# Three feed-forward layers: token tiles held still, paired gate and up columns moving, and a new order of the work of a unit

## The chip, the cores and the metric

The kernel runs on one core of one Trainium2 chip. The metric is the device time of one execution in microseconds. The core's engines work side by side, each on its own list of instructions in order: TensorE (PE) multiplies matrices into PSUM banks 0 to 7, VectorE (DVE), ScalarE (ACT) and GpSimd (POOL) do elementwise work, and SyncE (SP) issues most of the DMA transfers. Engines and transfers wait for one another through semaphores.

## The reference

Two transformer blocks on 256 tokens of width 1024 in float32. Cut to the feed-forward layers, which the change touches, and to what is computed beside them:

```python
def swiglu_ffn(x, w_in, w_out):
    gate, up = jnp.split(x @ w_in, 2, axis=-1)
    return (jax.nn.silu(gate) * up) @ w_out
# first block (D_FF = 2816)
x = x + 0.5 * swiglu_ffn(rms_norm(x, norm_ffn1), ffn1_w_in, ffn1_w_out)      # ffn1
x = x + token_mixer(rms_norm(x, norm_mix), ...)
x = x + 0.5 * swiglu_ffn(rms_norm(x, norm_ffn2), ffn2_w_in, ffn2_w_out)      # ffn2
x = rms_norm(x, norm_final)
# second block, two layers; mod is needed only here
mod = silu(c) @ w_ada[i] + b_ada[i]     # shifts, scales and gates, 6 x 1024 of each layer
x = x + g_a * neighborhood_attention(modulate(x, sh_a, sc_a), ...)
x = x + g_f * swiglu(modulate(x, sh_f, sc_f), ffn_w_gu, ffn_w_down)          # ffn3 (2816)
x = x + g_a * mla(...);  x = x + g_f * moe(...)   # 8 experts, 2 per token
```

## The kernel before, in words

All weights are float32 and are read once. The kernel splits every value into a high part, which the format fp32r holds, and a low part, the rest; a product (`product`, L340 to L346) is three matmuls: high by high (L344), and the two mixed ones (L345, L346). A chunk of weights is 1 MB, 128 partitions of 2048 numbers. There are three slots for chunks, each with one raw buffer, one high and one low buffer. `load` (L258, on SP, its DMA at L261) brings a chunk into the raw buffer as soon as `low` has done with the chunk before it; `high` (L263, on ACT, at L267) copies it, when it has landed and TensorE has done with the slot; `low` (L269, on DVE, at L271) subtracts. In a trace the buffers are sb_raw, sb_whi and sb_wlo; in the lists of order below each has the number of its slot.

The helper `ffn` (L656) writes one feed-forward layer in 11 units of 256 hidden channels. A unit j has three chunks, here called A (256 gate columns), B (256 up columns) and C (the 256 rows of the output weight). In ffn1 their slots are 0, 1 and 2. For A and B the weights are stationary (128x128) and the 256 tokens move, 48 matmuls a chunk (`p_in`); the result stands channel by token in bank 4 (gate) or 5 (up). ACT takes silu of the gate (`a_silu`), DVE multiplies by the up half into `h` (`v_mult`, L717), ACT copies the high part hhi (`a_hhi`, L697), DVE subtracts for the low part hlo (`v_hlo`, L709). `p_down` (C of the unit before) then has h stationary and 512 columns of C moving, 24 matmuls, accumulated over the units in banks 0 to 3. TensorE's order is A(j), down(j-1), B(j).

Beside this, the layers carry the work for `mod`: 32 pieces of 1.5 MB, one with each unit of ffn1 and ffn2 and with 10 units of ffn3. SP loads piece j into the single buffer `ada_raw` (`sp_ada`, L691) when the sums of the piece before are done (semaphore `ada_summed`); DVE multiplies its three 128x1024 tiles by the condition and sums them (`v_ada`, L732), waiting for the landing (`ada_landed`) before the first. In ffn2 SP also loads the attention's bias, one piece each in units 1, 3, 5 and 7 (L2019), just ahead of the mod piece, and GpSimd adds a window to it (L2031). In the first unit of ffn1 GpSimd's queue loads the constants (`sb_cst`) when the first mod piece is summed.

The second block's MoE has its own code with 56 units; it holds gathered tokens still, moves 512 paired columns, and turns its h by transposes on TensorE (L2448). The change does not touch it.

Of the kernel before, what the change touches and what calls it, by code (L numbers as in the profile page):

```python
# [163 lines left out]
def build_program(nc, a, out):  # L164
# [3 lines left out]
    with stack:  # L168
# [487 lines left out]
        def ffn(w, n, ada_first, ada_n, parts, following, ada_after=None, weight=None, rolled=False, prelude=None, halved=None,  # L656
                also=None, paired=False, ada_row=None):
# [95 lines left out]
            def p_in(e, j, s, dst, free_sem):  # L753
                if paired:
                    return p_pair(e, j, s, int(s == B_))
                e.wait_ge(s_lo[s], b0[s] + j + 2)
                if not isinstance(j, int) or u0 + j > 0:
                    e.wait_ge(free_sem, u0 + j)
                for m in range(CW // P):
                    for k in range(KT):  # L760
                        l = product(e, dst[:, m * T:(m + 1) * T], wtile(s, k * CW + m * P),
                                    (xhi[:, k, :], xlo[:, k, :]), k == 0, k == KT - 1)
                l.then_inc(s_used[s], 1)

            def p_first(e):

                if halved is None:
                    e.wait_ge(s_lo[A_], b0[A_] + 2)
                else:
                    e.wait_ge(halved, 1)  # L770
                if u0 > 0:
                    e.wait_ge(s_silu, u0)
                for k in range(KT):
                    if halved is not None and k == KT // 2:
                        e.wait_ge(s_lo[A_], b0[A_] + 2)
                    e.wait_ge(*parts[k])
                    for m in range(CW // P):
                        l = product(e, GATE[:, m * T:(m + 1) * T], wtile(A_, k * CW + m * P),
                                    (xhi[:, k, :], xlo[:, k, :]), k == 0 and m == 0, k == KT - 1, skip=True)
                l.then_inc(s_used[A_], 1)  # L780

            def p_down(e, j, s, nth, last=False):
# [55 lines left out]
            def sp_ffn(e):  # L838
# [12 lines left out]
                load(e, C_, b0[C_] + 1, w[1, 2])  # L851
# [3 lines left out]
                load(e, B_, b0[B_] + n - 1, w[n - 1, 1])  # L855
# [7 lines left out]
            def act_ffn(e):  # L863
# [18 lines left out]
            def dve_ffn(e):  # L882
                low(e, C_, b0[C_])
                low(e, A_, b0[A_] + 1)
                if has_ada(0):
# [9 lines left out]
                v_mult(e, n - 1)  # L895
# [6 lines left out]
            def pe_ffn(e):  # L902
                if paired:
                    p_pair(e, 0, A_, 0, parts)
                    p_pair(e, 0, B_, 1, parts)
                else:
                    p_first(e)
                    p_in(e, 0, B_, UP, s_mult)
# [282 lines left out]
        with ExitStack() as ctx:  # L1191
# [3 lines left out]
            def dense():  # L1195
# [7 lines left out]
                acc = ffn(a["moe"], EXPERTS * EXPERT_UNITS, 0, 0, parts, [], rolled=True, paired=True, weight=lambda j: (  # L1203
# [1611 lines left out]
```

## Time and profile before

| | |
|---|---|
| time, median of 3 runs | 1563.16 us (1560.55 to 1565.8) |
| the profiled execution's own time | 1566.01 us |
| its span in the trace | 1564.2 us |
| mean granted TensorE clock | 0.991 of full speed |
| TensorE busy | 1521.2 us (97% of the span) |
| VectorE busy | 1156.8 us (74%) |
| ScalarE busy | 870.3 us (56%) |
| GpSimd busy | 84.4 us (5%) |
| read from memory | 386.31 MB |

The span is the profiled stretch on the chip; the time of that execution is 1.8 us longer. A busy share is an average over stages with different limits, so the stage that a change touches has to be looked at by itself.

### The profile page before, as it was taken

To read this page: it belongs to the slowest core of one execution; us is meant where nothing else is said; L and a number is where in the kernel's file an instruction comes from. 1 tells how busy PE (TensorE), PEld (TensorE's weight loads), DVE (VectorE), ACT (ScalarE), POOL (GpSimd) and SP (SyncE) were. 2 spreads that over 40 slices of the span, in tenths; PEclk is the share of its full clock that TensorE was granted. 3 is DMA by queue.
4 is the path that set the end of the run, shared out by engine and by line. 5 is a ranking of instruction groups with operands and counts; after the bars stand their busy time and mean duration, and the time that the engine had idled before them with its cause. 6 is when DMAs were issued, how large, how long until landed. Compare 5 with 4: busy or idle time off the path is not lost.

```text
span 1564.2 us, 24358 instructions
## 1 busy us (share of the span) xinstructions
PE 1521.2 (97%) x10164; PEld 1329.2 (85%) x10164; DVE 1156.8 (74%) x1318; ACT 870.3 (56%) x1031; POOL 84.4 (5%) x90
## 2 busy tenths in 40 slices
PE   7999999999999999999999999999999999999998
PEld 7999979987999999968999986788888888888886
DVE  5766759775777776456767654579989888998996
ACT  6344457553443355365443435577777777777774
POOL 0100003220122200000000001000000000000000
PEclk9999999999999999999999999999999999999999
DMA  8877734223687774326877720459999998988983
GB/s 340 316 297 277 264 115 139 79 78 107 260 313 310 307 266 159 111 109 240 325 283 271 255 85 1 157 199 378 345 345 332 343 360 314 381 336 309 374 331 136
DMA packets 56800, 389.00 MB, mean 249 GB/s; under 512 B 10144, under 2 KB 10480, under 8 KB 12784
## 3 DMA queue, kind: packets, MB, share of 16 engines
q1 hardware_dynamic: 55280, 378.79, 65.2%
q0 software_dynamic: 1408, 8.60, 1.4%
q8 instruction: 83, 1.36, 0.3%
q14 instruction: 29, 0.24, 0.0%
HBM read 386.31 MB, written 1.06 MB: 248 GB/s over the span
## 4 chain that ended last, share of the span: by engine, by line
PE 89%; DVE 5%; ACT 3%; DMA 1%; issue 1%; DVEq 0%; ACTq 0%
PE bank L344 25%; PE bank L345 25%; PE bank L346 25%; PE bank L1329 4%; PE bank L1900 2%; DMA sb_ada_raw<-in_ada 1%; PE bank L2138 1%; PE bank L2100 1%; PE bank L589 1%; PE bank L2448 1%; DVE sb_wlo L271 1%; PE bank L2482 1%; PE bank L1956 1%; PE bank L1931 1%; DVE sb_ada_raw L732 1%
## 5 line engine op out<-in xcount | busy, mean ns | idle before, releaser
L271 DVE TENSOR_TENSOR sb_wlo<-sb_raw,sb_whi 128x2048 fp32r<-128x2048 f32 x135 | 312.1, 2313 | 163.1 <-ACT sb_whi L267 163.1
L344 PE MATMUL bank<-sb_xhi,sb_whi 128*128 128x256 f32 x1344 | 382.7, 285 | 4.1 <-DVE sb_xlo L631 2.0
L345 PE MATMUL bank<-sb_xlo,sb_whi 128*128 128x256 f32 x1344 | 380.7, 283 | 0.0
L346 PE MATMUL bank<-sb_xhi,sb_wlo 128*128 128x256 f32 x1344 | 380.5, 283 | 0.0
L267 ACT ACTIVATE sb_whi<-sb_raw 128x2048 fp32r<-128x2048 f32 x135 | 257.6, 1909 | 159.0 <-PE bank L346 151.0
L344 PEld LDWEIGHTS bank<-sb_xhi,sb_whi 128*128 128x128 f32 x1344 | 258.2, 192 | 8.3 <-issue 4.3
L345 PEld LDWEIGHTS bank<-sb_xlo,sb_whi 128*128 128x128 f32 x1344 | 258.2, 192 | 1.1
L346 PEld LDWEIGHTS bank<-sb_xhi,sb_wlo 128*128 128x128 f32 x1344 | 258.3, 192 | 0.0
L2412 DVE TENSOR_TENSOR sb_wlo<-sb_raw,sb_whi 128x2048 fp32r<-128x2048 f32 x84 | 190.8, 2284 | 14.0 <-ACT sb_whi L2406 13.2
L344 PE MATMUL bank<-sb_whi,sb_slots_hi 128*128 128x512 f32 x448 | 182.4, 407 | 0.0
L346 PE MATMUL bank<-sb_whi,sb_slots_lo 128*128 128x512 f32 x448 | 177.1, 395 | 0.0
L345 PE MATMUL bank<-sb_wlo,sb_slots_hi 128*128 128x512 f32 x448 | 176.8, 395 | 0.0
L2406 ACT ACTIVATE sb_whi<-sb_raw 128x2048 fp32r<-128x2048 f32 x84 | 160.9, 1917 | 25.5 <-PE bank L346 24.9
L344 PE MATMUL bank<-sb_whi,sb_hhi 128*128 128x512 f32 x368 | 144.1, 392 | 0.9 <-DVE sb_hlo L709 0.9
L346 PE MATMUL bank<-sb_whi,sb_hlo 128*128 128x512 f32 x368 | 143.9, 391 | 0.0
L345 PE MATMUL bank<-sb_wlo,sb_hhi 128*128 128x512 f32 x368 | 143.6, 390 | 0.0
L732 DVE CUSTOM_DVE_ANT_0 sb_ada_raw<-sb_ada_raw,sb_cact 128x1024 f32<-128x1024 f32 x96 | 121.5, 1292 | 15.3 <-DMA sb_ada_raw<-in_ada 15.2
L346 PEld LDWEIGHTS bank<-sb_whi,sb_slots_lo 128*128 128x128 f32 x448 | 84.1, 188 | 20.3
L345 PEld LDWEIGHTS bank<-sb_wlo,sb_slots_hi 128*128 128x128 f32 x448 | 84.4, 188 | 17.0
L344 PEld LDWEIGHTS bank<-sb_whi,sb_slots_hi 128*128 128x128 f32 x448 | 84.3, 188 | 16.3
L344 PEld LDWEIGHTS bank<-sb_whi,sb_hhi 128*128 128x128 f32 x368 | 69.1, 188 | 15.6 <-issue 1.1
L346 PEld LDWEIGHTS bank<-sb_whi,sb_hlo 128*128 128x128 f32 x368 | 69.1, 188 | 15.1
(454 smaller groups left out, 2369.2 us busy)
## 6 DMA issues: line engine op xcount, KB each, us to landing
sb_raw<-in_ffn SPq DMA_DIRECT2D x98, 1024.0 KB, 5.8
sb_raw<-in_moe SPq DMA_DIRECT2D x86, 1024.0 KB, 6.6
sb_ada_raw<-in_ada SPq DMA_DIRECT2D x32, 1536.0 KB, 8.5
sb_cst<-in_moe SPq DMA_DIRECT2D x28, 1024.0 KB, 6.7
sb_xn<-in_moe SPq DMA_DIRECT2D x27, 1024.0 KB, 6.9
sb_ada_raw<-in_moe SPq DMA_DIRECT2D x27, 1024.0 KB, 6.9
sb_raw<-in_w_in SPq DMA_DIRECT2D x13, 1024.0 KB, 4.8
sb_raw<-in_na_qk SPq DMA_DIRECT2D x8, 1024.0 KB, 5.1
```

Of the source, the lines that this page charges most:

```text
L267: e.activation(whi[s][:, :], raw[s][:, :], ACT.Copy).then_inc(s_hi[s], 1)
L271: e.tensor_tensor(wlo[s][:, :], raw[s][:, :], whi[s][:, :], ALU.subtract).then_inc(s_lo[s], 1)
L344: e.matmul(dst, wh, xh, start=first, stop=False, skip_group_check=skip)
L345: e.matmul(dst, wh, xl, start=False, stop=False, skip_group_check=skip)
L346: return e.matmul(dst, wl, xh, start=False, stop=last, skip_group_check=skip)
L589: l = e.matmul(tile(k)[:, b * P:(b + 1) * P], x[:, b, k * P:(k + 1) * P] if src is None else src[:, b * D + k * P:b * D + (k + 1) * P], di ...
L732: l = e.tensor_tensor_reduce(ada_raw[:, i, :], ada_raw[:, i, :], cact[:, :], 1.0, 0.0, ALU.mult, ALU.add, modsum[:, at:at + 1])
L1329: return pe.step(lambda e: e.matmul(o, l, r, start=start, stop=stop), *after)
L1900: m_score[i] = pe.step(lambda e, i=i, q=q: e.matmul(part(i, q), *scores(i, q), start=True, stop=True), *m_ready(i), m_sread.get(i - 2))
L1931: m = pe.step(lambda e, kb=kb, q=q, bk=bk, i=i: e.transpose(bk[:, kb * T + q * P:kb * T + (q + 1) * P], s[i % 4][:, q, kb * P:(kb + 1) * P ...
L2406: e.activation(highs[c % 4][:, :], ring[(c - 2) % NR], ACT.Copy).then_inc(m_hi, 1)
L2412: e.tensor_tensor(lows[c % 4][:, :], ring[(c - 2) % NR], highs[c % 4][:, :], ALU.subtract).then_inc(m_lo, 1)
```

## The change

In the three feed-forward layers the chunks A and B of a unit now both hold gate and up columns, paired: A for the first four blocks of 128 inputs, B for the last four, each block with 256 gate and 256 up columns (`pair_chunks`, which the MoE used already). `p_rows` holds 128 tokens still and moves 512 columns, 24 matmuls a chunk, so one token tile's gate and up halves stand in one bank: units take banks 4 and 5, or 6 and 7, in turn. The result stands token by channel. `a_silu_rows` and `v_mult_rows` work on it in two halves of 128x256, and `p_turn` turns h by four 128x128 transposes on TensorE into the unit's first bank, from where hhi and hlo are read. The output weights and `p_down` stay as they are.

The order of the work changes with it. TensorE: A(j), the transposes of unit j-1, B(j), down(j-1). SP loads C one unit later and B one unit earlier. ACT and DVE have new lists for a unit. The `rolled` branches are a fall-back that isn't run here. The core of the diff:

```diff
+            def a_silu_rows(e, j):
+                e.wait_ge(s_used[B_], b0[B_] + j + 2)
...
+                for b, count in enumerate((s_silu_first, s_silu)):
+                    e.activation(sil[:, b, :], IN(j)[b][:, 0:CW], ACT.Silu).then_inc(count, 1)
+            def v_mult_rows(e, j):
+                if u0 + j > 0:
+                    e.wait_ge(s_ht, u0 + j)
+                for b, count in enumerate((s_silu_first, s_silu)):
+                    e.wait_ge(count, u0 + j + 1)
+                    l = e.tensor_tensor(h[:, b, :], sil[:, b, :], IN(j)[b][:, CW:2 * CW], ALU.mult)
+                l.then_inc(s_mult, 1)
+            def p_rows(e, j, s, half, parts=None):
...
+                for k in range(KT // 2):
+                    at = half * KT // 2 + k
...
+                    cols = slice(k * 2 * CW, (k + 1) * 2 * CW)
+                    for b in range(NB):
+                        ts = slice(b * P, (b + 1) * P)
+                        l = product(e, IN(j)[b][:, :], (xhi[:, at, ts], xlo[:, at, ts]), (whi[s][:, cols], wlo[s][:, cols]),
+                                    at == 0, at == KT - 1)
+                l.then_inc(s_used[s], 1)
+                if half == 0 and j > 0:
+                    p_turn(e, j - 1)
+            def p_turn(e, j):
+                e.wait_ge(s_mult, u0 + j + 1)
+                for b in range(NB):
+                    for i in range(CW // P):
+                        l = e.transpose(IN(j)[0][:, i * T + b * P:i * T + (b + 1) * P], h[:, b, i * P:(i + 1) * P], ident)
+                l.then_inc(s_ht, 1)
...
             def sp_unit(e, j):
                 if has_ada(j):
                     sp_ada(e, j)
+                if not rolled:
+                    load(e, C_, b0[C_] + j, w[j, 2])
+                    load(e, A_, b0[A_] + j + 2, w[j + 2, 0])
+                    load(e, B_, b0[B_] + j + 2, w[j + 2, 1])
+                    return
                 load(e, B_, b0[B_] + j + 1, w[j + 1, 1])
                 load(e, A_, b0[A_] + j + 2, w[j + 2, 0])
                 load(e, C_, b0[C_] + j + 1, w[j + 1, 2])
             def act_unit(e, j):
+                if not rolled:
+                    if j > 1:
+                        high(e, C_, b0[C_] + j - 1)
+                    a_hhi(e, j - 1)
+                    high(e, A_, b0[A_] + j + 1)
+                    a_silu_rows(e, j)
+                    high(e, B_, b0[B_] + j + 1)
+                    return
...
             def dve_unit(e, j):
+                if not rolled:
+                    if j > 1:
+                        low(e, C_, b0[C_] + j - 1)
+                    if has_ada(j):
+                        v_ada(e, j, (0,))
+                    v_hlo(e, j - 1)
+                    low(e, A_, b0[A_] + j + 1)
+                    v_mult_rows(e, j)
+                    low(e, B_, b0[B_] + j + 1)
+                    if has_ada(j):
+                        v_ada(e, j, (1, 2))
+                    return
                 v_mult(e, j - 1)
                 v_hlo(e, j - 1)
                 low(e, B_, b0[B_] + j)
...
             def pe_unit(e, j):
-                p_in(e, j, A_, GATE, s_silu)
+                p_in(e, j, A_, 0)
+                if not rolled:
+                    p_in(e, j, B_, 1)
                 p_down(e, j - 1, C_, b0[C_] + j - 1)
-                p_in(e, j, B_, UP, s_mult)
...
             def dve_ffn(e):
                 low(e, C_, b0[C_])
                 low(e, A_, b0[A_] + 1)
+                if not rolled:
+                    v_mult_rows(e, 0)
+                    low(e, B_, b0[B_] + 1)
                 if has_ada(0):
                     v_ada(e, 0, range(ADA_T))
                 units(e, dve_unit)
```

How DVE's list changes is shown at the start of ffn1, and again in a later unit. Before, behind the low part of A(1) (slot 0) the three sums of piece 0 stood (L732), and unit 1 began with the multiplication (L717) and hlo of unit 0 (L709); its first sum, which waits for the landing of piece 1, came behind hlo and the low parts of B and A:

```order
L271 TENSOR_TENSOR sb_wlo0<-sb_raw0,sb_whi0 128x2048 [waits high_ready0]
L732 ISA sb_ada_raw,sb_modsum<-sb_ada_raw,sb_cact 128x1024 [waits condition_ready,ada_landed]
L732 ISA sb_modsum 128x1
L732 ISA sb_ada_raw,sb_modsum<-sb_ada_raw,sb_cact 128x1024
L732 ISA sb_modsum 128x1
L732 ISA sb_ada_raw,sb_modsum<-sb_ada_raw,sb_cact 128x1024
L732 ISA sb_modsum 128x1
L717 TENSOR_TENSOR sb_h<-sb_sil,bank5 128x512 [waits silu_done,weights_used1]
L709 TENSOR_TENSOR sb_hlo<-sb_h,sb_hhi 128x512 [waits h_high]
L271 TENSOR_TENSOR sb_wlo1<-sb_raw1,sb_whi1 128x2048 [waits high_ready1]
L271 TENSOR_TENSOR sb_wlo0<-sb_raw0,sb_whi0 128x2048 [waits high_ready0]
L732 ISA sb_ada_raw,sb_modsum<-sb_ada_raw,sb_cact 128x1024 [waits ada_landed]
```

Now (the same lines of code are L784, L715 and L761) the multiplications of unit 0 and the low part of B(1) (slot 1) stand ahead of the sums of piece 0, and the first sum of piece 1 stands right behind them and ahead of hlo of unit 0:

```order
L715 TENSOR_TENSOR sb_h<-sb_sil,bank4 128x256 [waits silu_first_tokens]
L715 TENSOR_TENSOR sb_h<-sb_sil,bank5 128x256 [waits silu_done]
L271 TENSOR_TENSOR sb_wlo1<-sb_raw1,sb_whi1 128x2048 [waits high_ready1]
L784 ISA sb_ada_raw,sb_modsum<-sb_ada_raw,sb_cact 128x1024 [waits condition_ready,ada_landed]
L784 ISA sb_modsum 128x1
L784 ISA sb_ada_raw,sb_modsum<-sb_ada_raw,sb_cact 128x1024
L784 ISA sb_modsum 128x1
L784 ISA sb_ada_raw,sb_modsum<-sb_ada_raw,sb_cact 128x1024
L784 ISA sb_modsum 128x1
L784 ISA sb_ada_raw,sb_modsum<-sb_ada_raw,sb_cact 128x1024 [waits ada_landed]
L784 ISA sb_modsum 128x1
L761 TENSOR_TENSOR sb_hlo<-bank4,sb_hhi 128x512 [waits h_high]
```

In unit 2 and later, DVE's list of the changed kernel reads as follows (slot 2 is C, of the unit before); between the last sum of one piece and the wait for the next piece there is one low part, where before there were two of them, the multiplication and hlo:

```order
L271 TENSOR_TENSOR sb_wlo2<-sb_raw2,sb_whi2 128x2048 [waits high_ready2]
L784 ISA sb_ada_raw,sb_modsum<-sb_ada_raw,sb_cact 128x1024 [waits ada_landed]
L784 ISA sb_modsum 128x1
L761 TENSOR_TENSOR sb_hlo_odd0<-bank6,sb_hhi_odd0 128x512 [waits h_high]
L271 TENSOR_TENSOR sb_wlo0<-sb_raw0,sb_whi0 128x2048 [waits high_ready0]
L715 TENSOR_TENSOR sb_h<-sb_sil,bank4 128x256 [waits silu_first_tokens,h_turned]
L715 TENSOR_TENSOR sb_h<-sb_sil,bank5 128x256 [waits silu_done]
L271 TENSOR_TENSOR sb_wlo1<-sb_raw1,sb_whi1 128x2048 [waits high_ready1]
L784 ISA sb_ada_raw,sb_modsum<-sb_ada_raw,sb_cact 128x1024
L784 ISA sb_modsum 128x1
```

On SP, in ffn1 before, a piece of mod was followed by B, A and C:

```order
L691 DMA sb_ada_raw<-in_ada 128x3072
L261 DMA sb_raw1<-in_ffn1 128x2048 [waits low_ready1]
L261 DMA sb_raw0<-in_ffn1 128x2048 [waits low_ready0]
L261 DMA sb_raw2<-in_ffn1 128x2048 [waits low_ready2]
L691 DMA sb_ada_raw<-in_ada 128x3072 [waits ada_summed]
L261 DMA sb_raw1<-in_ffn1 128x2048 [waits low_ready1]
```

Now it is followed by C, A and B; the load that stands just ahead of each piece is that of B instead of C:

```order
L693 DMA sb_ada_raw<-in_ada 128x3072
L261 DMA sb_raw1<-in_ffn1 128x2048 [waits low_ready1]
L261 DMA sb_raw0<-in_ffn1 128x2048 [waits low_ready0]
L261 DMA sb_raw1<-in_ffn1 128x2048 [waits low_ready1]
L693 DMA sb_ada_raw<-in_ada 128x3072 [waits ada_summed]
L261 DMA sb_raw2<-in_ffn1 128x2048 [waits low_ready2]
```

## Rows read from the trace of the kernel before

**Rows 1.** The page: chain that ended last, by line; two of the costliest groups.

```profile
PE bank L344 25%; PE bank L345 25%; PE bank L346 25%; PE bank L1329 4%; PE bank L1900 2%; DMA sb_ada_raw<-in_ada 1%; PE bank L2138 1%; PE bank L2100 1%; PE bank L589 1%; PE bank L2448 1%; DVE sb_wlo L271 1%; PE bank L2482 1%; PE bank L1956 1%; PE bank L1931 1%; DVE sb_ada_raw L732 1%
...
L267 ACT ACTIVATE sb_whi<-sb_raw 128x2048 fp32r<-128x2048 f32 x135 | 257.6, 1909 | 159.0 <-PE bank L346 151.0
...
L732 DVE CUSTOM_DVE_ANT_0 sb_ada_raw<-sb_ada_raw,sb_cact 128x1024 f32<-128x1024 f32 x96 | 121.5, 1292 | 15.3 <-DMA sb_ada_raw<-in_ada 15.2
```

**Rows 2.** PE's timeline, ffn3: start us, us, engine, line, operation.

```profile
782.70 0.40 PE L344 MATMUL bank<-sb_whi,sb_hhi 128*128 128x512 f32 x1
...
788.17 0.28 PE L344 MATMUL bank<-sb_xhi,sb_whi 128*128 128x256 f32 x1
...
799.68 0.39 PE L344 MATMUL bank<-sb_whi,sb_hhi_odd 128*128 128x512 f32 x1
...
805.28 0.28 PE L344 MATMUL bank<-sb_xhi,sb_whi 128*128 128x256 f32 x1
```

**Rows 3.** PE's timeline, two transposes of the MoE between 512-column matmuls.

```profile
1213.47 0.38 PE L2448 MATMUL bank<-sb_cst,sb_h 128*128 128x128 f32 x2
...
1213.93 0.39 PE L345 MATMUL bank<-sb_wlo,sb_slots_hi 128*128 128x512 f32 x1
```

**Rows 4.** DVE's timeline, one unit of ffn3.

```profile
770.44 1.22 DVE L732 CUSTOM_DVE_ANT_0 sb_ada_raw<-sb_ada_raw,sb_cact 128x1024 f32<-128x1024 f32 x1
...
771.58 1.22 DVE L732 CUSTOM_DVE_ANT_0 sb_ada_raw<-sb_ada_raw,sb_cact 128x1024 f32<-128x1024 f32 x1
...
773.40 2.29 DVE L271 TENSOR_TENSOR sb_wlo<-sb_raw,sb_whi 128x2048 fp32r<-128x2048 f32 x1 [0.59 <-ACT sb_whi L267]
...
778.53 0.69 DVE L709 TENSOR_TENSOR sb_hlo<-sb_h,sb_hhi 128x512 fp32r<-128x512 f32 x1 [0.70 <-ACT sb_hhi L697]
```

**Rows 5.** SP's timeline: three weight loads of unit 1, one of ffn2 later.

```profile
20.01 0.33 SPq L261 DMA_DIRECT2D sb_raw<-in_ffn  x1
...
400.93 0.43 SPq L261 DMA_DIRECT2D sb_raw<-in_ffn  x1
...
735.93 0.43 SPq L261 DMA_DIRECT2D sb_raw<-in_ffn  x1
...
443.58 0.33 SPq L261 DMA_DIRECT2D sb_raw<-in_ffn  x1
```

**Rows 6.** DMA, us to landing: 20.0, 29.9, 179.8, 400.9, 444.7, 735.9, 775.7, 776.8.

```profile
sb_raw<-in_ffn SPq DMA_DIRECT2D x1, 1024.0 KB, 8.0
...
sb_ada_raw<-in_ada SPq DMA_DIRECT2D x1, 1536.0 KB, 9.6
...
sb_ada_raw<-in_ada SPq DMA_DIRECT2D x1, 1536.0 KB, 6.4
...
sb_raw<-in_ffn SPq DMA_DIRECT2D x1, 1024.0 KB, 10.8
...
sb_ada_raw<-in_ada SPq DMA_DIRECT2D x1, 1536.0 KB, 11.2
...
sb_raw<-in_ffn SPq DMA_DIRECT2D x1, 1024.0 KB, 9.4
...
sb_raw<-in_ffn SPq DMA_DIRECT2D x1, 1024.0 KB, 4.7
...
sb_ada_raw<-in_ada SPq DMA_DIRECT2D x1, 1536.0 KB, 8.5
```

**Rows 7.** PE's timeline, the first output product of ffn1, ffn2 and ffn3.

```profile
32.35 0.40 PE L344 MATMUL bank<-sb_whi,sb_hhi 128*128 128x512 f32 x1
...
415.29 0.40 PE L344 MATMUL bank<-sb_whi,sb_hhi 128*128 128x512 f32 x1
...
748.53 0.47 PE L344 MATMUL bank<-sb_whi,sb_hhi 128*128 128x512 f32 x1 [0.90 <-DVE sb_hlo L709]
```

**Rows 8.** DVE's timeline, ffn2, while GpSimd works on the bias.

```profile
460.13 3.37 DVE L271 TENSOR_TENSOR sb_wlo<-sb_raw,sb_whi 128x2048 fp32r<-128x2048 f32 x1
```

**Rows 9.** Windows table, behind ffn2: busy us by engine, PEclk, DMA share, GB/s.

```profile
588.50:591.80 3.30, 2.98 (x14) 2.99 (x15) 2.19 (x8) 1.80 (x8) 0.00 (x0) 0.50 0.00 0
```

More of the change, by code:

```diff
@@ L699, in a_silu, with turned_h @@
+            def p_turn(e, j):
[4 more added lines that the diff above has]
+                l.then_inc(s_ht, 1)
+            def turned_h(j):
+                return h[:, :, :] if rolled else IN(j)[0][:, :].rearrange("p (k t) -> p k t", k=2)
             def a_silu(e, j):
-                whole = B_ if paired else A_
@@ L751, in p_pair, with p_in, p_down @@
                 l.then_inc(s_used[s], 1)
[L753 to L782, printed above, removed]
+            def p_in(e, j, s, half):
+                return p_pair(e, j, s, half) if rolled else p_rows(e, j, s, half)
+            def p_down(e, j, s, nth, last=False, between=None):
                 e.wait_ge(s_lo[s], nth + 2)
@@ L790, in p_down @@
                     ts = slice(b * P, (b + 1) * P)
+                    if between is not None and (k, i) == (1, 0):
+                        p_turn(e, between)
                     l = product(e, bank[i][:, :], (hi[:, k, ts], lo[:, k, ts]), (whi[s][:, cols], wlo[s][:, cols]),
@@ L850, in sp_ffn @@
                 load(e, A_, b0[A_] + 2, w[2, 0])
-                load(e, C_, b0[C_] + 1, w[1, 2])
+                if rolled:
+                    load(e, C_, b0[C_] + 1, w[1, 2])
+                else:
+                    load(e, B_, b0[B_] + 2, w[2, 1])
                 units(e, sp_unit)
@@ L854, in sp_ffn @@
                     sp_ada(e, n - 2)
-                load(e, B_, b0[B_] + n - 1, w[n - 1, 1])
+                if rolled:
+                    load(e, B_, b0[B_] + n - 1, w[n - 1, 1])
+                else:
+                    load(e, C_, b0[C_] + n - 2, w[n - 2, 2])
                 load(e, A_, b0[A_] + n, w[n - 1, 2])
@@ L902, in pe_ffn @@
             def pe_ffn(e):
[L903 to L908, printed above, removed]
+                first = p_pair if rolled else p_rows
+                first(e, 0, A_, 0, parts)
+                first(e, 0, B_, 1, parts)
                 units(e, pe_unit)
                 pe_unit(e, n - 2)
-                p_in(e, n - 1, A_, GATE, s_silu)
-                p_in(e, n - 1, B_, UP, s_mult)
-                p_down(e, n - 2, C_, b0[C_] + n - 2)
+                p_in(e, n - 1, A_, 0)
+                p_in(e, n - 1, B_, 1)
+                p_down(e, n - 2, C_, b0[C_] + n - 2, between=None if rolled else n - 1)
                 p_down(e, n - 1, A_, b0[A_] + n, True)
@@ L1202, in dense @@
                     l.wait(mc)
[L1203 removed]
+                acc = ffn(a["moe"], EXPERTS * EXPERT_UNITS, 0, 0, parts, [], rolled=True, weight=lambda j: (
                     comb[:, bass.ds(j // EXPERT_UNITS, 1), :] if not isinstance(j, int) else
```

65 lines of the change are left out of this document (46 added, 19 removed).

## The prediction

> **What bounds the kernel now.** I read the page's chain first: three lines of `product`, L344 to L346, hold 25% of the span each, the sums of mod (L732) 1% and the loads of mod 1% [rows 1]. So TensorE sets the end nearly everywhere, and the reader should see that nothing else is long. The groups say how near the others are: DVE waited only 15.2 us in the whole run for pieces of mod, over 96 sums, and `high` takes 1.91 us a chunk and waits for TensorE, not for data [rows 1]. PE's timeline then gives the unit: one `p_down` from 782.70 to 788.17, the two input chunks from 788.17 to 799.68, the next `p_down` to 805.28 [rows 2]. That is 11.51 us of input and 5.47 or 5.60 us of output, 17.05 a unit on average with no gap. DVE's timeline gives what DVE does in a unit: three sums at a pitch of 1.14 us, three low parts of 2.29, a multiplication and hlo, the latter 0.69 [rows 4]. With the multiplication taken as long as hlo that is 11.7 of 17.05 us. A change of TensorE's work is thus worth what its matmuls cost, provided that DVE's new order keeps TensorE fed; both have to be worked out.
>
> **TensorE's work.** Removed: 96 matmuls of 256 columns a unit, 11.51 / 96 = 0.1199 us each. Added: 48 of 512 columns. The trace has this form in `p_down`: 5.47 / 24 = 0.228 us, or 5.60 / 24 = 0.233 in the odd unit [rows 2]. I take the first, 48 x 0.228 = 10.94; the other gives 11.20. Also added: four transposes a unit. In the MoE two of them and one 512-column matmul take 1213.93 - 1213.47 = 0.46 us [rows 3], so two cost 0.23 and four 0.46. The unit becomes 10.94 + 0.46 - 11.51 = -0.11 us, over 33 units -3.6; by the slower pitch +0.15, or +5. TensorE's part is small either way.
>
> The row has 256 columns at 0.1199 us and 512 at 0.228, a ratio of 1.90, so longer moving saves 5% of it [rows 2]. The Trainium skill ("TensorE: Matmul & The Clock Gate", section "Back-to-back issue gap") gives N / 2.4 + 2.5 ns for the gap, which is 109 and 216 ns: it would let the pairing save 96 x 0.109 - 48 x 0.216 = 0.12 us a unit instead of 0.57, and with the transposes the unit would be 0.34 longer, 11 us over all. The trace disagrees with the 109 and is 5% above the 216, so the sum goes by the rows.
>
> The silu and multiplication in halves, and hhi and hlo read from PSUM, are costed at nothing on TensorE: they lie beside B(j) and the next A, 5.47 us each. Without that cover `p_turn` would wait for a multiplication, 0.7 us.
>
> **DVE's order and the loads of mod.** This is where I look for the cost. Piece j is loaded only when the sums of piece j-1 are done, and two of those now end DVE's unit. Then DVE has one low part (2.29) and stands at the landing; behind that wait are hlo of unit j-1, for which `p_down` waits, and the low part of A(j+1). Before, two low parts, a multiplication and hlo lay between, and hlo was never behind the wait. Let L be the time from issue to landing. DVE's unit is L + 1.14 (first sum) + 0.69 + 2.29 + 0.69 + 2.29 + 2.28 = L + 9.4. TensorE's is 10.94 + 0.46 + 5.5 = 16.9, so TensorE is fed while L is under 7.5.
>
> The shortest L is 6.4, alone on the queue; beside weights it is 8.5, issued at 776.8 when 1 MB had been issued at 775.7 that took 4.7 and landed at 780.4: the piece came 4.9 behind it [rows 6]. After the change 1 MB (B) goes out 2.28 us ahead of the piece (the two sums), so 4.7 + 4.9 - 2.3 = 7.3. Between 6.4 and 7.3 I take 7.0: steady units stay with TensorE, at no cost. By 8.5 they would take 17.9.
>
> **The start of each layer.** Here nothing has run ahead. Low of B(1) comes behind its load, high (1.9) and low (2.3); then three sums (3.4), then the load of piece 1, its landing, a first sum and hlo (2.0 with their signals), then `p_down(0)`. Before, `p_down(0)` stood ahead of B(1) and waited for none of this: it began at 32.35, 415.29 and 748.53 [rows 7].
> - ffn1: B(1) issued at 20.0 [rows 5], 8.0 to landing [rows 6], low done 32.2, sums 35.6. Piece 1 took 9.6, beside the constants that follow the first sums [rows 6], and these still follow them: 45.2, `p_down(0)` at 47.3, 14.9 late.
> - ffn2: issued at 400.9, 10.8, low 415.9, sums 419.4. The bias goes ahead of the piece. Later in ffn2 the same three, a weight load at 443.58, bias, piece, ended at 444.7 + 11.2 = 455.9, 12.3 behind the first [rows 5, 6]. From 416.0: 428.3. Sum and hlo run beside GpSimd, which stretched a low part to 3.37 from 2.29 [rows 4, 8], so 2.7: 431.0, 15.7 late.
> - ffn3: issued at 735.9, 9.4, low 749.5, sums 752.9, L 6.8: 759.7, `p_down(0)` 761.7, 13.2 late.
>
> In return B(1) is done by then. Behind `p_down(0)` lay half a unit of input and nine units, 5.75 + 9 x 11.51 = 109.3; now nine units and ten rounds of transposes, 98.5 + 4.6 = 103.1: -6.2 a layer, which already holds TensorE's gain.
>
> Two more terms. In units 3, 5 and 7 of ffn2 the bias makes L 12.3 - 2.3 = 10.0, and DVE's unit, 0.7 slower beside GpSimd, 20.1: 3.2 over 16.9, 9.6 for three. The second unit of ffn1 still has small loads beside it; L halfway, 8.3, gives +0.8.
>
> The start leaves TensorE idle from the end of B(1) (5.5 after its low part; 755.0 in ffn3) to `p_down(0)`: 6.7 us in ffn3, 9.6 and 9.6 in the others. Behind ffn2 such a pause is followed by 3.30 us at a granted clock of 0.50, the lower level (1.2 GHz) [rows 9]; that loses 1.65 each, 5.0 in all.
>
> **The sum.** ffn1 14.9 - 6.2 + 0.8 = 9.5; ffn2 15.7 - 6.2 + 9.6 = 19.1; ffn3 13.2 - 6.2 = 7.0; clock 5.0: +40.6. The profiled execution took 1566.0, so 1606.6; it lies 2.8 above the median of the runs, and against 1563.2 I say 1604.
>
> **Bounds.** Every piece alone, L 6.4: ffn1 -3.2 at the start and -0.8 behind it, ffn3 -0.4; the bias free, ffn2 -2.5 for L (8.9 in the sum) and -0.7 at the start, -9.6 later; the clock untouched, -5: -22, 1582. Upwards: L 8.5 in some 22 units without bias, +1.0 each, 1626; the pitch of 0.233, +9.
>
> **The rivals.**
> - *A: the steady units too are set by the loop of sums and loads.* For it: 8.5 is the row at hand in ffn3 [rows 6]; against it: the load ahead goes earlier. 1604 + 20 = 1624.
> - *B: loads find the queue free and the stalls are short.* The order of loads is looser behind C; against it, the 8.0 to 10.8 of the first loads. 1582.
> - *C, the other side: TensorE never waits for a piece,* and only its own saving is left, 1563 - 4 = 1559. At the start of ffn3 the piece goes out at 752.9 and B(1) ends at 755.0, so this needs the landing and 2 us of DVE within 2.1 us, L near zero; the shortest row is 6.4. Only if sums and loads are not chained as I read them.
> - *D: the transposes don't overlap.* A pair took 0.38 [rows 3] against some 0.16 by which a 512-column matmul's row outlasts its pitch [rows 2], so 0.27 each when alone: four take 1.09 instead of 0.46, over 33 units +21, 1625. The trace's pair speaks against it. The Trainium skill (the same page, "Part 4: PE-mode transpose") tells of about 275 ns in a kernel, which would be this case; the row of a pair at 0.23 disagrees.
>
> **How the numbers follow.** A measurement of this kernel can tell about 0.3%, some 4.7 us, from no change. Forecast 0.52 (its own range 1590 to 1618), A 0.18, B 0.13, D 0.07, C 0.10. C's 1559 lies at the edge: 0.05 faster, 0.05 no change. Slower: 0.89, with 0.01 for a B that vanishes. The range from 1578 to 1628 leaves out C and the tails, and holds 8 in 10.
>
> **What would show it.** PE in ffn3: input of a unit 10.9 plus about 0.46, `p_down` unchanged. The first `p_down` near 47, 431 less what ffn1 shifts it, and 13 us late in ffn3, each waited for from hlo, with hlo behind a sum that waits for mod. DVE's idle time for the pieces grows from 15 us to well over 100, since it waits some 4 to 5 us in each unit, mostly hidden. Units 3, 5, 7 of ffn2 longer by 3. I am wrong if steady units in ffn1 or ffn3 exceed 17.3 us (A, or D if the transposes show it), or if the first `p_down` follows B(1) without a gap (C).

## The result and the profile after

The changed kernel takes 1595.09 us (median of 4 runs, 1590.72 to 1597.3) against 1564.48 of the kernel before beside it; the ratio is 1.0197, interval [1.0177, 1.0217]. It is 30.6 us slower; 40.6 were forecast, and the time lies in the range. The profiled execution has a span of 1595.5 us, 31.3 above that of before.

The page of the changed kernel: the chain that ended last by engine and by line, and the group of the sums of mod (busy and mean, then idle time ahead and what ended it). It answers to [rows 1].

```profile
PE 80%; DVE 9%; DMA 6%; ACT 3%; issue 1%; DVEq 0%; SPq 0%; ACTq 0%
...
PE bank L344 22%; PE bank L346 22%; PE bank L345 22%; DMA sb_ada_raw<-in_ada 4%; PE bank L1405 4%; DVE sb_wlo L271 2%; DVE sb_ada_raw L784 2%; DMA sb_raw<-in_ffn 2%; PE bank L1976 1%; ACT sb_whi L267 1%; PE bank L589 1%; PE bank L2214 1%; PE bank L2176 1%; PE bank L2524 1%; PE bank L2558 1%
...
L784 DVE CUSTOM_DVE_ANT_0 sb_ada_raw<-sb_ada_raw,sb_cact 128x1024 f32<-128x1024 f32 x96 | 114.6, 1221 | 126.2 <-DMA sb_ada_raw<-in_ada 126.2
```

The three lines of `product` have fallen from 25% to 22% each, and the loads of mod have risen from 1% to 4% of the chain. The sums did the same work, 114.6 us, but DVE stood 126.2 us at the landings where it had stood 15.2.

PE's timeline of one unit of ffn3, first its output, then A, the transposes, B and the next output (start, us, engine, line, operation):

```profile
818.17 0.39 PE L344 MATMUL bank<-sb_whi,sb_hhi 128*128 128x512 f32 x1
...
823.61 0.39 PE L344 MATMUL bank<-sb_whi,sb_xhi 128*128 128x512 f32 x1
...
829.05 0.60 PE L746 MATMUL bank<-sb_cst,sb_h 128*128 128x128 f32 x4
...
829.40 0.48 PE L344 MATMUL bank<-sb_whi,sb_xhi 128*128 128x512 f32 x1
829.72 0.39 PE L345 MATMUL bank<-sb_wlo,sb_xhi 128*128 128x512 f32 x1
...
834.97 0.39 PE L344 MATMUL bank<-sb_whi,sb_hhi_odd 128*128 128x512 f32 x1
```

From start to start A takes 5.44 us, the four transposes 0.35, B 5.57: 11.36 in place of 11.51 [rows 2], and the outputs 5.44 and 5.60 where they took 5.47 and 5.60. The first matmul of B, behind the transposes, takes 0.32 to the next one instead of 0.23, so part of the transposes' price lies in B: read as the prediction read the pair of the MoE, together with the matmul behind them, they cost 829.72 - 829.05 - 0.23 = 0.44. A unit that waits for nothing is 0.15 us shorter, and TensorE's own work became less.

PE's timeline again, the first output product of ffn1, ffn2 and ffn3. In brackets stand the idle time ahead and what ended it:

```profile
44.41 0.76 PE L344 MATMUL bank<-sb_whi,sb_hhi 128*128 128x512 f32 x1 [6.01 <-DVE sb_hlo L761]
...
436.82 0.77 PE L344 MATMUL bank<-sb_whi,sb_hhi 128*128 128x512 f32 x1 [7.17 <-DVE sb_hlo L761]
...
781.45 0.76 PE L344 MATMUL bank<-sb_whi,sb_hhi 128*128 128x512 f32 x1 [4.87 <-DVE sb_hlo L761]
```

In [rows 7] these began at 32.35, 415.29 and 748.53, the last after 0.90 us of waiting. Now each waits for hlo, with B(1) done. Measured from the first matmul of the layer, they start 11.4, 13.6 and 12.8 us later. The wait in ffn3 is the shortest because B(1) itself was slow there: TensorE had waited 2.10 us for its low part, and B(1) then took 7.2 us from 769.22 on, with a granted clock of 0.50 from 770.5 to 773.5. That cost nothing, since hlo came later still. Why hlo is late, DVE's timeline shows at the start of ffn3:

```profile
766.88 2.29 DVE L271 TENSOR_TENSOR sb_wlo<-sb_raw,sb_whi 128x2048 fp32r<-128x2048 f32 x1 [4.36 <-ACT sb_whi L267]
...
769.09 1.22 DVE L784 CUSTOM_DVE_ANT_0 sb_ada_raw<-sb_ada_raw,sb_cact 128x1024 f32<-128x1024 f32 x1
...
779.47 1.23 DVE L784 CUSTOM_DVE_ANT_0 sb_ada_raw<-sb_ada_raw,sb_cact 128x1024 f32<-128x1024 f32 x1 [6.87 <-DMA sb_ada_raw<-in_ada]
...
780.62 0.69 DVE L761 TENSOR_TENSOR sb_hlo<-bank,sb_hhi 128x512 fp32r<-128x512 f32 x1
...
781.22 2.28 DVE L271 TENSOR_TENSOR sb_wlo<-sb_raw,sb_whi 128x2048 fp32r<-128x2048 f32 x1
```

The low part of B(1) ends at 769.1, three sums follow, and then DVE stands 6.87 us at the landing of piece 1. hlo starts at 780.62, right behind that sum, and TensorE at 781.45. The DMA rows of the piece that is waited for, in ffn1, ffn2 and ffn3 (issued at 35.3, 427.3 and 772.6; the last number is us to landing):

```profile
sb_ada_raw<-in_ada SPq DMA_DIRECT2D x1, 1536.0 KB, 7.1
...
sb_ada_raw<-in_ada SPq DMA_DIRECT2D x1, 1536.0 KB, 7.5
...
sb_ada_raw<-in_ada SPq DMA_DIRECT2D x1, 1536.0 KB, 6.8
```

The windows table for ffn3, from the first output product on (busy us of PE, PEld, DVE, ACT, POOL; granted clock; DMA share; GB/s):

```profile
781.40:784.70 3.30, 3.25 (x8) 2.61 (x9) 3.30 (x4) 0.00 (x0) 0.00 (x0) 0.50 0.13 20
...
784.70:789.80 5.10, 5.10 (x19) 4.06 (x18) 3.96 (x5) 0.00 (x0) 0.00 (x0) 0.73 0.92 342
```

The clock is 0.50 behind the pause and 0.73 in the stretch after it. The 24 matmuls take 8.34 us where they take 5.44 elsewhere, in ffn1 and ffn2 8.23 and 8.32.

The three layers, from the first input matmul to the end of the last output product, in both profiled executions:

| | before, us | after, us | difference | forecast, with a third of the clock's 5.0 |
|---|---|---|---|---|
| ffn1 | 189.9 | 198.5 | +8.6 | +11.2 |
| ffn2 | 188.6 | 201.7 | +13.1 | +20.8 |
| ffn3 | 189.1 | 198.5 | +9.4 | +8.7 |

Together +31.1 of the 31.3 us of the spans; what lies between the layers comes out even.

### The profile page after: what moved, and what is told of

It is laid out like the page before. It is cut to its first block, busy times and chain, and to the rows that moved or that the text cites. A ratio compares the mean times of both kernels' runs of the same rounds, so it can differ in the third digit from the quotient of the medians.

```text
span 1595.5 us, 21487 instructions
## 1 busy us (share of the span) xinstructions
PE 1526.8 (96%) x8712; PEld 1265.2 (79%) x8712; DVE 1146.7 (72%) x1351; ACT 872.7 (55%) x1064; POOL 76.1 (5%) x90
## 4 chain that ended last, share of the span: by engine, by line
PE 80%; DVE 9%; DMA 6%; ACT 3%; issue 1%; DVEq 0%; SPq 0%; ACTq 0%
PE bank L344 22%; PE bank L346 22%; PE bank L345 22%; DMA sb_ada_raw<-in_ada 4%; PE bank L1405 4%; DVE sb_wlo L271 2%; DVE sb_ada_raw L784 2%; DMA sb_raw<-in_ffn 2%; PE bank L1976 1%; ACT sb_whi L267 1%; PE bank L589 1%; PE bank L2214 1%; PE bank L2176 1%; PE bank L2524 1%; PE bank L2558 1%
## 5 line engine op out<-in xcount | busy, mean ns | idle before, releaser
L344 PE MATMUL bank<-sb_whi,sb_xhi 128*128 128x512 f32 (+1 forms) x736 | 280.8, 382 | 6.2 <-DVE sb_wlo L271 4.7
L346 PE MATMUL bank<-sb_whi,sb_xlo 128*128 128x512 f32 (+1 forms) x736 | 276.5, 376 | 0.0
L345 PE MATMUL bank<-sb_wlo,sb_xhi 128*128 128x512 f32 (+1 forms) x736 | 276.3, 375 | 0.0
L784 DVE CUSTOM_DVE_ANT_0 sb_ada_raw<-sb_ada_raw,sb_cact 128x1024 f32<-128x1024 f32 x96 | 114.6, 1221 | 126.2 <-DMA sb_ada_raw<-in_ada 126.2
L344 PE MATMUL bank<-sb_whi,sb_hhi 128*128 128x512 f32 x368 | 148.3, 403 | 20.9 <-DVE sb_hlo L761 20.9
L344 PEld LDWEIGHTS bank<-sb_whi,sb_xhi 128*128 128x128 f32 x736 | 139.6, 190 | 33.3 <-DVE sb_wlo L271 6.0
L346 PEld LDWEIGHTS bank<-sb_whi,sb_xlo 128*128 128x128 f32 x736 | 139.3, 189 | 25.3
L345 PEld LDWEIGHTS bank<-sb_wlo,sb_xhi 128*128 128x128 f32 x736 | 139.6, 190 | 23.7
```

What stands on the lines that cost most here:

```text
L344: e.matmul(dst, wh, xh, start=first, stop=False, skip_group_check=skip)
L345: e.matmul(dst, wh, xl, start=False, stop=False, skip_group_check=skip)
L346: return e.matmul(dst, wl, xh, start=False, stop=last, skip_group_check=skip)
L784: l = e.tensor_tensor_reduce(ada_raw[:, i, :], ada_raw[:, i, :], cact[:, :], 1.0, 0.0, ALU.mult, ALU.add, modsum[:, at:at + 1])
```

## The experiments

Theory 1 is that of the prediction: the place of the first sum in DVE's list costs the time, because what stands behind it waits for the landing of a piece. Theory 2 is that the paired form itself costs it. Each ratio is to the kernel before, timed beside the run.

**All sums at the end of the unit.**

```diff
-                    if has_ada(j):
-                        v_ada(e, j, (0,))
                     v_hlo(e, j - 1)
                     low(e, A_, b0[A_] + j + 1)
                     v_mult_rows(e, j)
                     low(e, B_, b0[B_] + j + 1)
                     if has_ada(j):
-                        v_ada(e, j, (1, 2))
+                        v_ada(e, j, (0, 1, 2))
```

> The changed kernel with all three sums of a piece at the end of DVE's unit, so that hlo never stands behind the landing of a piece; nothing else differs. Theory 1 (the place of the first sum costs the time: hlo of unit 0 behind the landing of piece 1, and the lower clock after that pause): the first output product of each layer starts when B(1) ends, near 38.2, and 7.4 and 6.8 us earlier within ffn2 and ffn3; its 24 matmuls take 5.5 us instead of 8.3; the bias units lose their 1 us each. 9.1 + 10.2 + 9.6 + 3 = 32 us less, 1563 to 1567 us. Theory 2 (the paired form itself costs it, by transposes, halves, reads from PSUM): the start moves little, 1588 or more.

1563.43 us, ratio 0.9979 [0.9966, 0.9991]. PE's timeline, the first output products, and the page's group of the sums:

```profile
37.69 0.39 PE L344 MATMUL bank<-sb_whi,sb_hhi 128*128 128x512 f32 x1
...
419.14 0.39 PE L344 MATMUL bank<-sb_whi,sb_hhi 128*128 128x512 f32 x1
...
749.30 0.39 PE L344 MATMUL bank<-sb_whi,sb_hhi 128*128 128x512 f32 x1
...
L784 DVE CUSTOM_DVE_ANT_0 sb_ada_raw<-sb_ada_raw,sb_cact 128x1024 f32<-128x1024 f32 x96 | 115.6, 1252 | 5.5 <-DMA sb_ada_raw<-in_ada 5.5
```

None of the three waits, and DVE stands 5.5 us at landings. The paired form stayed whole, and so did ACT's new list and SP's new order of loads, and all of the 30 us are gone: theory 2 is out. The kernel is even a little faster than before. In the profiled executions the three layers are 2.5 us shorter than before: 0.15 us in each of 33 units would make 5, and 3.5 us of waits are left, ahead of B(1) and of the last transposes; the kernel before had 1.2 within its layers.

**The same sum put first in the old form.** In the kernel before, the first sum goes to the head of DVE's unit:

```diff
+                if has_ada(j):
+                    v_ada(e, j, (0,))
                 v_mult(e, j - 1)
                 v_hlo(e, j - 1)
                 low(e, B_, b0[B_] + j)
                 low(e, A_, b0[A_] + j + 1)
                 if has_ada(j):
-                    v_ada(e, j, (0, 1))
+                    v_ada(e, j, (1,))
```

> The kernel before with one move: the first sum of a piece stands at the head of DVE's unit, ahead of the multiplication and hlo of the unit before. Theory 1: the old form pays as well, and more: the first output product of ffn1 at 39.6 + 1.1 + 0.7 + 0.7 = 42.1 instead of 32.4, the other two layers about 10 later as well, and DVE's unit becomes L + 11.7, 18.1 at L = 6.4 and 20.2 at 8.5, over the 17.05 of TensorE in every unit: 1 to 3 us in some 29 units. 1620 to 1680 us. Theory 2: the place of the sum is harmless in the old form, 1564 us.

1804.33 us, ratio 1.1507 [1.1484, 1.153]: the direction of theory 1, far beyond its figure. DVE's timeline of one unit of ffn1, ACT's copy of C in it, and PE's two output products around it:

```profile
91.22 1.23 DVE L732 CUSTOM_DVE_ANT_0 sb_ada_raw<-sb_ada_raw,sb_cact 128x1024 f32<-128x1024 f32 x1 [7.65 <-DMA sb_ada_raw<-in_ada]
...
92.37 0.68 DVE L717 TENSOR_TENSOR sb_h<-sb_sil,bank 128x512 f32<-128x512 f32 x1
...
93.75 0.69 DVE L709 TENSOR_TENSOR sb_hlo<-sb_h,sb_hhi 128x512 fp32r<-128x512 f32 x1 [0.69 <-ACT sb_hhi L697]
...
95.55 4.58 DVE L271 TENSOR_TENSOR sb_wlo<-sb_raw,sb_whi 128x2048 fp32r<-128x2048 f32 x2 [1.11 <-ACT sb_whi L267]
...
103.91 2.29 DVE L271 TENSOR_TENSOR sb_wlo<-sb_raw,sb_whi 128x2048 fp32r<-128x2048 f32 x1 [2.65 <-ACT sb_whi L267]
...
101.96 1.91 ACT L267 ACTIVATE sb_whi<-sb_raw 128x2048 fp32r<-128x2048 f32 x1 [4.17 <-PE bank L346]
...
94.58 0.76 PE L344 MATMUL bank<-sb_whi,sb_hhi 128*128 128x512 f32 x1 [5.00 <-DVE sb_hlo L709]
...
118.34 0.64 PE L344 MATMUL bank<-sb_whi,sb_hhi_odd 128*128 128x512 f32 x1 [4.97 <-DVE sb_hlo_odd L709]
```

From one output product to the next it is 23.8 us, and each waits 5 us for hlo. The loop of landing (7.6 us) and sums now holds the whole unit: the expected L + 11.7 lacked 0.7 us ahead of hlo, 1.1 ahead of the low parts and 2.7 ahead of that of C, in which DVE waits for ACT. The last of these closes the loop: ACT's copy of C waits 4.17 us for TensorE, that is for the end of the output product which the late hlo held up, and the sum that releases the buffer stands behind the low part of C. TensorE's unit is 6.7 us longer, 5.0 of it the wait; the rest is the output product at a granted clock of 0.51 from 94.5 to 97.9. So the order costs in either form. The changed kernel is off lightly: its loop has only 9.4 us of DVE's work, and its last sums stand behind the low part of B, whose slot TensorE leaves ahead of the output product.

**A busy wait.** This kernel adds 26 matmuls into bank 0 ahead of the wait for hlo of unit 0; the output product then begins the bank anew:

```diff
                 e.wait_ge(s_lo[s], nth + 2)
-                e.wait_ge(s_hlo, u0 + j + 1)
                 hi, lo = hbuf(j)
+                if not rolled and j == 0:
+                    e.wait_ge(s_hhi, u0 + 1)
+                    for _ in range(26):
+                        e.matmul(bank[0][:, :], hi[:, 0, 0:P], whi[s][:, 0:512], start=True, stop=True)
+                e.wait_ge(s_hlo, u0 + j + 1)
```

> The changed kernel with 26 added matmuls of 512 columns ahead of the wait for hlo of unit 0 in each layer (into bank 0, which the output product then begins anew). They take 26 x 0.228 = 5.9 us of a pause of 6.3 to 7.4. If the slow first output product (8.2 to 8.3 us instead of 5.5) comes from the granted clock after the pause: each takes 5.5 again, 8.4 us less in all, 1587 us, PEclk 1.00 behind the pause. If it comes from the data or the weight loads: 8.3 us stay and the time is 1595.

1597.15 us, ratio 1.0174 [1.0146, 1.0201], not apart from the changed kernel's 1.0197. The windows table of the pause and the first output product of ffn3:

```profile
774.60:786.40 11.80, 11.64 (x51) 9.30 (x50) 7.49 (x8) 2.46 (x3) 0.00 (x0) 1.00 0.66 255
```

The clock is 1.00 all through and the output product takes 5.6 us, so it was the clock that stretched it. But the time did not come back where it was expected: ffn3 is 3.1 us shorter (195.4 instead of 198.5), ffn1 and ffn2 not at all (198.6 and 202.0). Outside the three layers this execution is 3.9 us longer than that of the changed kernel, so its span is no shorter either. PE's waits for hlo behind the first output product of ffn1, in the changed kernel and then in this one (total us, times, longest), and PE's timeline of the seventh output product of ffn2 in this one:

```profile
PE bank L344 <- DVE sb_hlo_odd L761: 0.6, 1, 0.6
```

```profile
PE bank L344 <- DVE sb_hlo_odd L761: 2.0, 2, 1.5
...
542.59 0.71 PE L344 MATMUL bank<-sb_whi,sb_hhi 128*128 128x512 f32 x1 [2.18 <-DVE sb_hlo L761]
```

In ffn1 and ffn2 of these executions, what the clock gave back was lost again. In ffn1 the first hlo was done 1.4 us later than in the changed kernel (32.2 us behind the layer's first matmul, not 30.8), and the next output product waited 1.5 us; by the sixth, which waits for hlo in both kernels, both are 119 us into the layer. In ffn2 TensorE is still 1.2 us ahead at the seventh, but waits 2.18 us there instead of 1.15, and the granted clock behind that wait is 0.56 from 542.3 to 546.2. So the loop of sums and landings sets the pace for some units behind the start of ffn1 and ffn2, and slow matmuls cost little beside it. This rests on one execution of each kernel, whose landings differ.

**The first sum moved in unit 1 alone.**

```diff
-                    if has_ada(j):
+                    if has_ada(j) and j > 1:
                         v_ada(e, j, (0,))
...
                     if has_ada(j):
-                        v_ada(e, j, (1, 2))
+                        v_ada(e, j, (1, 2) if j > 1 else (0, 1, 2))
```

> The changed kernel with the first sum moved to the end of DVE's unit in unit 1 alone; units 2 and later as in the changed kernel. If the cost is one of the cold start (first loads, first sums in a row): the first output product starts with the end of B(1), nothing waits later, 1567 us. If it is one of order (a loop of landing and sums, L + 9.4 long, in which hlo stands behind the landing, gets into step with TensorE only through one stall): the first output product starts early, but the second waits 5 to 7 us for hlo, and the time stays at 1588 to 1598 us.

1582.64 us, ratio 1.0089 [1.0072, 1.0106]: between the two. PE's timeline, the second output product of each layer, and the DMA rows of piece 2 (issued at 46.7, 441.6 and 781.3):

```profile
59.20 0.48 PE L344 MATMUL bank<-sb_whi,sb_hhi_odd 128*128 128x512 f32 x1 [4.01 <-DVE sb_hlo_odd L761]
...
452.04 0.77 PE L344 MATMUL bank<-sb_whi,sb_hhi_odd 128*128 128x512 f32 x1 [5.79 <-DVE sb_hlo_odd L761]
...
790.20 0.47 PE L344 MATMUL bank<-sb_whi,sb_hhi_odd 128*128 128x512 f32 x1 [0.36 <-DVE sb_hlo_odd L761]
```

```profile
sb_ada_raw<-in_ada SPq DMA_DIRECT2D x1, 1536.0 KB, 10.5
...
sb_ada_raw<-in_ada SPq DMA_DIRECT2D x1, 1536.0 KB, 8.4
...
sb_ada_raw<-in_ada SPq DMA_DIRECT2D x1, 1536.0 KB, 6.9
```

In ffn1 and ffn2 the pause has moved to the second output product, 4.0 and 5.8 us; in ffn3, where the piece lands in 6.9 us instead of 10.5 and 8.4, TensorE waits only 0.36 us for hlo. So both halves were true: with the landing ahead of hlo the loop has to be met by a pause wherever a landing is long, but the first unit, with three sums in a row behind a late B(1), is the worst place for it.

**A third of each piece.** One tile is loaded and summed three times:

```diff
-                e.dma_start(ada_raw[:, :, :], a["ada"][ada_first + j]).then_inc(s_ada_raw, 16)
+                some = slice(0, 1 if ada_first + j else ADA_T)
+                e.dma_start(ada_raw[:, some, :], a["ada"][ada_first + j][:, some, :]).then_inc(s_ada_raw, 16)
...
-                    l = e.tensor_tensor_reduce(ada_raw[:, i, :], ada_raw[:, i, :], cact[:, :], 1.0, 0.0, ALU.mult, ALU.add,
+                    to, of = ((1, 2, 0)[i], 0) if g else (i, i)
+                    l = e.tensor_tensor_reduce(ada_raw[:, to, :], ada_raw[:, of, :], cact[:, :], 1.0, 0.0, ALU.mult, ALU.add,
```

> The changed kernel with pieces of mod of 0.5 MB instead of 1.5 (one tile is loaded and summed three times, so mod is not the reference's); everything else as in the changed kernel. Theory 1 (the landing ahead of hlo): 1 MB alone takes 4.7 and 1.5 MB 6.4, so 0.5 MB about 3.0 when alone; the pause ahead of the first output product shrinks from 6.3, 7.4 and 6.8 to some 3, 4 to 6 and 3.4, and the 1 us of the bias units goes: 8 to 13 us less, 1582 to 1590 us. If the wait is one of the queue's order or of a fixed time, and not of the bytes: 1595 or more.

1576.34 us, ratio 1.006 [1.004, 1.008], by the ratios some 21 us under the changed kernel where 5 to 13 were expected. The first output products:

```profile
40.56 0.47 PE L344 MATMUL bank<-sb_whi,sb_hhi 128*128 128x512 f32 x1 [2.91 <-DVE sb_hlo L762]
...
428.48 0.76 PE L344 MATMUL bank<-sb_whi,sb_hhi 128*128 128x512 f32 x1 [4.53 <-DVE sb_hlo L762]
...
765.11 0.52 PE L344 MATMUL bank<-sb_whi,sb_hhi 128*128 128x512 f32 x1 [2.88 <-DVE sb_hlo L762]
```

The pauses are 2.9, 4.5 and 2.9 us, as expected from the bytes. The rest was left out of the sum: piece 0 is smaller as well in ffn2 and ffn3, so B(1) lands sooner behind it, and the wait of 1.3 and 2.3 us ahead of B(1) goes too; no later unit waits for hlo; and a shorter pause may cost less of the clock, which isn't taken apart here. Two of the ten executions took 1567 us at a mean granted clock of 0.995 and 0.996, the others 1574 to 1578 at 0.987 to 0.992; why is open.

**hlo ahead of the first sum**, with the low part of A(j+1) still behind it:

```diff
+                    v_hlo(e, j - 1)
                     if has_ada(j):
                         v_ada(e, j, (0,))
-                    v_hlo(e, j - 1)
                     low(e, A_, b0[A_] + j + 1)
```

> The changed kernel with one exchange in DVE's unit: hlo ahead of the first sum, the low part of A(j+1) still behind it. If hlo alone is what the landing holds up: the time of the kernel with all sums at the end, 0.998 of the kernel before. If everything behind the wait counts: the first output product starts with the end of B(1), but A(2) then waits for its low part, by 45.9 - 43.6 = 2.3 us in ffn1, some 3.5 in ffn2 and 2.8 in ffn3 by the landings in the changed kernel, and a lower clock may follow; 9 to 13 us above the kernel with the sums at the end, 1.004 to 1.007.

1576.56 us, ratio 1.0064 [1.0045, 1.0082], inside the second expectation. PE's timeline, the first matmul of A(2) in each layer:

```profile
46.52 0.50 PE L344 MATMUL bank<-sb_whi,sb_xhi 128*128 128x512 f32 x1 [2.34 <-DVE sb_wlo L271]
...
433.94 0.79 PE L344 MATMUL bank<-sb_whi,sb_xhi 128*128 128x512 f32 x1 [4.61 <-DVE sb_wlo L271]
...
769.10 0.50 PE L344 MATMUL bank<-sb_whi,sb_xhi 128*128 128x512 f32 x1 [2.22 <-DVE sb_wlo L271]
```

The first output product comes on time now, and A(2) waits 2.3, 4.6 and 2.2 us for its low part. hlo was only the first in line; whatever DVE does behind the landing is late.

**B(1) ahead of piece 0**, with all sums at the end:

```diff
+                if not rolled:
+                    load(e, B_, b0[B_] + 1, w[1, 1])
                 if has_ada(0):
...
                     sp_ada(e, 0)
-                if not rolled:
-                    load(e, B_, b0[B_] + 1, w[1, 1])
```

> All sums at the end of the unit, as before, and SP loads B(1) of each layer ahead of piece 0 instead of behind it. If the pause that is left between the first transposes and B(1), 1.1 us in ffn2 and 2.3 in ffn3, is the landing of B(1) behind piece 0, both go: 3.4 us less than with the sums at the end alone, a ratio of about 0.995 to the kernel before. Rival: piece 0 lands some 4 us later, and its sums hold hlo of unit 0; they would have to end after 429 in ffn2 for that. Then no gain, 0.998.

1560.96 us, ratio 0.9981 [0.9969, 0.9992], no different from 0.9979. PE's timeline of the first transposes and B(1) of ffn3, in the changed kernel and then in this one:

```profile
766.53 0.60 PE L746 MATMUL bank<-sb_cst,sb_h 128*128 128x128 f32 x4
...
769.22 0.50 PE L344 MATMUL bank<-sb_whi,sb_xhi 128*128 128x512 f32 x1 [2.10 <-DVE sb_wlo L271]
```

```profile
743.70 0.60 PE L746 MATMUL bank<-sb_cst,sb_h 128*128 128x128 f32 x4
...
744.05 0.48 PE L344 MATMUL bank<-sb_whi,sb_xhi 128*128 128x512 f32 x1
```

The wait is gone, and in the profiled executions ffn2 and ffn3 are 1.3 and 2.1 us shorter than with the sums at the end alone (186.6 and 186.1), ffn1 0.6 us longer. The timed runs don't show it; with intervals of 2 us either way they can't exclude it either, and this stays open.

**And the last unit's second sum behind its multiplication:**

```diff
                 if has_ada(n - 1):
-                    v_ada(e, n - 1, (0, 1))
+                    v_ada(e, n - 1, (0,))
                 low(e, A_, b0[A_] + n)
                 (v_mult if rolled else v_mult_rows)(e, n - 1)
+                if has_ada(n - 1):
+                    v_ada(e, n - 1, (1,))
                 v_hlo(e, n - 1)
```

> As the kernel with B(1) first; in addition, in the last unit of a layer, the second sum of the last piece stands behind the multiplication instead of ahead of it. The pause of 0.5 us ahead of the last transposes in ffn1 and ffn2 goes: 1 us less, which is below what a comparison shows; ratio 0.994 to 0.996. Rival: the sum delays hlo of the last unit by as much, nothing gained.

1559.93 us, ratio 0.9965 [0.9951, 0.9979]: with B(1) first and the sums at the end this has the lowest ratio of all, 0.35% or 5.5 us under the kernel before. Its interval overlaps those of the two kernels with 0.998. In the profiled execution the last transposes of ffn1 and ffn2 wait no more; that the edit is worth 1 us is in keeping with the ratio and not shown.

## Why the prediction was right, step by step

The likeliest case happened, for the reason that was given: hlo behind the landing of a piece, with the pause at the start of each layer. The experiments show it by taking the wait away (0.9979), by making it smaller (1.006) and by putting it into the old form (1.1507).

- *TensorE's work.* Right: a unit -0.15 us where -0.11 was worked out. The transposes cost 0.44 where 0.46 was taken, and the 512-column matmuls came at 5.44 / 24 = 0.227 instead of 0.228. Rival D, transposes one after another, is out: the four start 108 ns apart, though the row of each lasts 272. The Trainium skill ("TensorE: Matmul & The Clock Gate", "Part 4: PE-mode transpose") tells of about 275 ns for one in a kernel. As the length of a row the trace agrees (272 ns); the prediction set this length against the price of a pair and read a disagreement that isn't there.
- *Steady units stay with TensorE.* Right: units of 16.8 and 17.0 us, pieces that land in 7.1 us in the median (7.0 was taken), and behind the start of ffn1 0.6 us of waiting in all, behind a piece that took 8.3. The shortest landing in the kernel before is 6.2 us (issued at 563.6), not the 6.4 of [rows 6], which moves the bounds by 0.2 us a piece. Rival A is out as a cost, but not by much: in ffn3 hlo is done only 0.2 to 0.8 us ahead of the fourth to seventh output products, and with the clock kept up, the units of ffn1 wait 2.0 us.
- *The start.* Right in place and kind; 11.4, 13.6 and 12.8 us late against 14.9, 15.7 and 13.2. The pieces landed in 7.1, 7.5 and 6.8 us; 9.6, 8.9 and 6.8 had been taken, the 6.8 without a row for it. In ffn1 I had kept the 9.6 that the piece took before and put it down to the constants. They follow the piece by 0.65 us in both kernels, so they don't explain the difference. What differs is the load ahead: before, two chunks stood ahead of the piece, and it landed 5.8 us behind the second (39.6 and 33.8); now there is one, and the piece landed 5.8 us behind that (42.4 and 36.6).
- *The bias units.* The term that was most in error, 9.6 us: the pieces landed in 8.6, 8.8 and 9.1 us, not 10.0, and the three waits for hlo in these units are the 2.8 us of the first row here (PE's waits from 445 to 600, then the pieces issued at 463.8 and 498.6); another 0.2 us in ffn2 fall on a unit without bias. By the prediction's own sum such landings would still cost 6.1 us. It left out that hlo can be ready early in the unit before: it was, by 3.6, 1.0 and 0 us, and which covers a part. The rows:

```profile
PE bank L344 <- DVE sb_hlo L761: 2.8, 3, 1.1
...
sb_ada_raw<-in_ada SPq DMA_DIRECT2D x1, 1536.0 KB, 8.6
...
sb_ada_raw<-in_ada SPq DMA_DIRECT2D x1, 1536.0 KB, 8.8
```

- *The clock.* Too low at the place, 1.65 us a layer where the first output products lost 2.8 to 2.9. The row it came from [rows 9] stands behind a pause of 2.3 us; the pauses here are 4.9 to 7.2, and in ffn1 the clock was 0.50 for all of 44.4 to 50.2. But a clock kept up would not give the 8.6 us back: with the busy wait only ffn3 was shorter, by 3.1 us, 0.7 of it because hlo came earlier. Behind a pause the loop may be the slower one, and then what TensorE loses to the clock is covered.

With the measured terms the prediction's sum nearly closes, the -6.2 us a layer included: ffn1 11.4 - 6.2 + 0.6 + 2.8 = 8.6, ffn2 13.6 - 6.2 + 3.0 + 2.9 = 13.3 against 13.1, ffn3 12.8 - 6.2 + 0.2 + 2.9 = 9.7 against 9.4. Of the 10 us by which the sum was too high, 7.7 lie in ffn2 and 2.6 in ffn1. It was luck that they are not more: the starts and the bias units were taken 12.6 us too high together, the clock's loss 3.6 too low, and the two partly cancel.

## What to carry to other kernels

When a list of an engine is rewritten, look at each wait for a transfer and ask what stands behind it, and how long ago the transfer could start: the buffer was released at the end of one unit and waited for at the head of the next, and a landing of 7 us that more than half a unit had hidden came into the open. Side work belongs behind all that the main chain needs in a unit, release and wait together. A pause in the path is to be priced once, as a chain: what the pause costs elsewhere, here the clock, may be hidden by the next turn of the same loop.

## Not expected of the hardware

Behind the pause of 4.87 us in ffn3 the granted clock was 0.50 (the lower level, 1.2 GHz) from 781.40 to 784.70 and 0.73 on average over the next 5.1 us; from one row of the kernel before, 3.3 us at 0.50 had been taken as the whole. With 26 matmuls in the pause it stayed at 1.00.

Ahead of this, the clock had already fallen to 0.50 once in ffn3, from 770.5 to 773.5, behind a wait of 2.10 us ahead of B(1). The same wait took 1.79 us in the kernel with unit 1 alone moved, where the clock fell as well (0.50 from 767 to 770), and 1.80 us with all sums at the end, where it stayed at 1.00. So the length of the wait alone doesn't decide it, and what does is open.
